# The mixers' norm of a hybrid decoder trunk: squares in fp32, summed over the channel chunks by VectorE, two bf16 parts for TensorE

**Profile.** The page is one execution under the profiler, slowest core; times in us unless marked ns, Lnnn a source line. Parts: engine busy times, 40 slices in busy tenths (PEclk is TensorE's granted clock), DMA queues, the critical chain, the costliest instruction groups (busy, mean ns, idle before and its releaser), DMA issues.

```text
span 4360.6 us, 75151 instructions; the slowest of 8 cores (4355.9 to 4361.3 us)
## 1 busy us (share of the span) xinstructions
PE 4265.4 (98%) x28848; PEld 2793.4 (64%) x28848; DVE 2493.7 (57%) x3162; ACT 1957.4 (45%) x2298; POOL 405.8 (9%) x900
## 2 busy tenths in 40 slices
PE   5999999999999999999999999999999999999997
PEld 3666666666666666666666666666666666666665
DVE  4556546637636645654663663664565466366463
ACT  4535534623633543453463363354355246336432
POOL 1100001100000000110000010111000001011100
PEclk9999999999999999999999999999999999999999
DMA  7665666565655656566655565556665555556566
GB/s 164 114 113 98 115 112 110 106 115 109 121 109 102 114 108 114 106 113 113 124 108 109 103 119 104 107 107 119 113 125 105 111 108 107 105 105 119 106 114 133
DMA packets 84159, 491.14 MB, mean 113 GB/s; under 512 B 12320, under 2 KB 23584, under 8 KB 39072
## 3 DMA queue, kind: packets, MB, share of 16 engines
q0 software_dynamic: 64512, 461.40, 58.0%
q1 hardware_dynamic: 19152, 24.51, 2.2%
q10 hardware_dynamic: 144, 0.43, 0.0%
HBM read 937.46 MB, written 12.97 MB: 218 GB/s over the span
## 4 chain that ended last, share of the span: by engine, by line
PE 89%; DVE 4%; ACT 3%; issue 2%; DMA 1%; DVEq 0%; ACTq 0%; POOL 0%; SPq 0%; POOLq 0%
PE psa L244 89%; DVE w L905 2%; ACT L557 1%; DVE w L959 1%; DMA x_sb<-xT 1%; ACT w L671 1%; ACT w L661 0%; DVE w L952 0%; DMA wmem<-W1r 0%; DVE x_sb L883 0%; DMA wmem<-W2r 0%; DVE x_sb L866 0%; ACT w L644 0%; DVE X L1016 0%; ACT w L577 0%
## 5 line engine op out<-in xcount | busy, mean ns | idle before, releaser
L244 PE MATMUL psa<-X,wmem 128*128 128x346 bf16 (+3 forms) x23808 | 3541.5, 310 | 20.7 <-DVE w L910 6.2
L244 PEld LDWEIGHTS psa<-X,wmem 128*128 128x128 bf16 x23808 | 2301.0, 97 | 1238.1 <-issue 37.4
L244 PE MATMUL psa<-zz,wmem 128*128 128x346 bf16 (+1 forms) x4224 | 641.4, 311 | 0.0
L244 PEld LDWEIGHTS psa<-zz,wmem 128*128 128x128 bf16 x4224 | 413.3, 98 | 209.2
L781 ACT ACTIVATE w<-w 128x692 f32<-128x692 f32 (+1 forms) x264 | 206.2, 781 | 617.4 <-DVE w L1055 387.3
L557 ACT ACT_TABLE_LOAD x326 | 418.3, 1283 | 7.2 <-PEq L40 1.5
L995 DVE TENSOR_TENSOR w<-w,psa 128x692 f32<-128x692 f32 (+1 forms) x96 | 84.2, 877 | 494.8 <-PE psa L244 494.8
L1052 DVE SCALAR_TENSOR_TENSOR w<-psa,vecs_sb,w 128x692 f32<-128x692 f32 (+1 forms) x264 | 247.9, 939 | 176.6 <-ACT w L794 175.8
L1042 DVE TENSOR_TENSOR zz<-w,psa 128x692 bf16<-128x692 f32 (+1 forms) x264 | 231.5, 877 | 185.7 <-ACT w L781 183.8
L794 ACT ACTIVATE w<-psa,vecs_sb 128x692 f32<-128x692 f32 (+1 forms) x264 | 245.4, 929 | 162.5 <-PE psa L244 160.1
L905 DVE SCALAR_TENSOR_TENSOR w<-psa,vecs_sb,w 128x692 f32<-128x692 f32 (+1 forms) x288 | 269.8, 937 | 49.8 <-ACT w L603 28.9
(11 more groups left out here) (106 smaller groups left out, 2329.7 us busy)
## 6 DMA issues: line engine op xcount, KB each, us to landing
wmem<-W5r POOLq DMA_DIRECT2D x132, 1024.0 KB, 8.9
wmem<-W1r POOLq DMA_DIRECT2D x96, 1280.0 KB, 11.3
wmem<-W2r POOLq DMA_DIRECT2D x96, 1024.0 KB, 8.7
wmem<-W6r POOLq DMA_DIRECT2D x96, 704.0 KB, 8.8
wmem<-W3r POOLq DMA_DIRECT2D x24, 1024.0 KB, 8.6
x_sb<-xT SPq DMA_DIRECT2D x2, 2768.0 KB, 30.7
yT<-x_sb SPq DMA_DIRECT2D x4, 1384.0 KB, 10.3
x_sb<-xT SPq DMA_DIRECT2D x4, 696.0 KB, 31.0
```

The source lines that it names most:

```text
L244: ins = t.matmul(psa[:, bank, 0:n], ws[k], xs[k], start=(start and k == 0), stop=(stop and k == len(ws) - 1))
```

**Old kernel.**

- three timed runs: 4649.17 us median, 4362.89 lowest, 5205.0 highest
- the profiled execution: 4363.12 us, its cores 4355.9 to 4361.3 us
- granted TensorE clock of the cores: 0.997 to 0.998
- PE (TensorE matmul): busy 4265.4 us, 98% of the span, 28848 matmuls
- PEld (TensorE weight load): busy 2793.4 us, 64%
- DVE (VectorE): busy 2493.7 us, 57%
- ACT (ScalarE): busy 1957.4 us, 45%
- POOL (GpSimd): busy 405.8 us, 9%
- DMA: 491.14 MB at a mean of 113 GB/s; HBM read at 218 GB/s

**Task.**

```python
def _rmsnorm(x, g):
    xf = x.astype(jnp.float32)
    y = xf * lax.rsqrt(jnp.mean(xf * xf, axis=-1, keepdims=True) + EPS)
    return (y * g.astype(jnp.float32)).astype(x.dtype)

def _layer(x, ...):
    hn = _rmsnorm(x, norm_mix)
    proj = hn @ w_in                                  # (B,T,D_IN)
    ...
    x = x + (sigmoid(g_A) * y_a + sigmoid(g_B) * y_b) @ w_o
    hf = _rmsnorm(x, norm_ffn)
    ...
    x = x + (jax.nn.silu(uc) * (hf @ ffn_w_gate)) @ ffn_w_down
```

**Patch.** ScalarE now squares one chunk j of x over both halves of the tokens (692 or 696 wide) and writes it in fp32: chunk 0 into the accumulator W[5], the others in turn into W[4] and W[6]. The eight squares stand in pairs behind the sigmoids of m = 1, 2, 3 and 4. VectorE adds chunks 1 to 7 to the accumulator, in fp32, at the head of its work on m = 1 (one add) and m = 2, 3 and 4 (two adds each). At the head of m = 5 it splits the total into a bf16 part and the bf16 rest. Behind m = 5 TensorE multiplies the two parts by the matrix of 1/1024, once for each half of the tokens, into the two banks of one pair, and ScalarE copies both out at once. The place behind m = 2 and its copy are gone. The norm ahead of the ConvFFN, the first norm and the final norm of groups 1 and 2 are untouched.

```diff
--- before.py
+++ after.py
@@ -134,6 +134,11 @@
 
         SIGA, SIGB = [W[1], W[3]], [W[2], W[0]]
 
+
+        acc = W[5]
+        parts = [W[4][:].bitcast(BF16)[:, k * WN:(k + 1) * WN] for k in range(2)]
+        SQ = [W[4], W[6]]
+
         def sqn(h, w):
             return W[4 + h][:].bitcast(BF16)[:, 0:4 * w].rearrange("p (c n) -> p c n", c=4)
 
@@ -165,6 +170,7 @@
         a_sa, a_sb = sem("a_sa"), sem("a_sb")
         a_t0f, a_silu, a_stf = sem("a_t0f"), sem("a_silu"), sem("a_stf")
 
+        v_acc, v_hi, v_lo = sem("v_acc"), sem("v_hi"), sem("v_lo")
         v_const, v_pre, v_tab = sem("v_const"), sem("v_pre"), sem("v_tab")
         v_h1, v_h2, v_y = sem("v_h1"), sem("v_h2"), sem("v_y")
         v_cx, v_cxs, v_ua, v_ca, v_cas, v_ya = (
@@ -406,8 +412,8 @@
                         t.wait_ge(a_sa, N8 + 1)
                     else:
                         t.wait_ge(v_ma, N8 + m)
-                        if m == 3 or m == 6:
-                            t.wait_ge(a_cs, 2 * U + m // 3)
+                        if m == 6:
+                            t.wait_ge(a_cs, U + 1)
                     pair(0, [Ws[m][:, k, 0, :] for k in range(DC)], ya, w, p_ya)
                     if m == 0:
                         t.wait_ge(a_sb, N8 + 1)
@@ -422,11 +428,14 @@
                     if m + 1 < DC:
                         merge_in(m + 1)
                     merge_out(m)
-                    if m == 2 or m == 5:
-
-                        t.wait_ge(a_sq1, 4 * U + 2 * (m // 3) + 2)
+                    if m == 5:
+
+                        t.wait_ge(v_hi, U + 1)
+                        t.wait_ge(v_lo, U + 1)
                         t.wait_ge(v_ma, N8 + m + 1)
-                        sums(0, sqn(0, w2), sqn(1, w2), w2, p_s1)
+                        for lt in range(2):
+                            group(lt, [ones_bf[:]] * 2, [p[:, lt * w2:(lt + 1) * w2] for p in parts], w2,
+                                  p_s1 if lt else None)
 
 
                 W3 = []
@@ -696,31 +705,31 @@
                 g2 = (g + 1) % NG
                 w2 = width(g2)
 
-                def sq_next(lt):
-                    c0, c1 = cols(g2, lt)
-                    if lt == 0:
+                def sq_next(j):
+                    if j == 0:
                         if U < 2:
                             a.wait_ge(d_xg[U], 16)
                         else:
                             a.wait_ge(v_xd, 8 * (U - 1))
-                        a.wait_ge(v_H, N8 + 8)
                         a.wait_ge(v_B2, N8 + 8)
-                    else:
-                        a.wait_ge(p_s1, 2 * U + 1)
-                    for h in range(2):
-                        a.activation(sqn(h, w2), x_sb[:, 4 * h:4 * h + 4, c0:c1], AF.Square).then_inc(a_sq1, 1)
-
-                def sums_out(lt):
-                    a.wait_ge(p_s1, 2 * U + lt + 1)
-                    if lt == 0:
+                    elif j == 1:
                         a.wait_ge(v_yb, N8 + 8)
                         a.wait_ge(g_h, N8 + 8)
-                    a.copy(rsn[:, lt * w2:(lt + 1) * w2], psa[:, 0, 0:w2]).then_inc(a_cs, 1)
+                    elif j == 2:
+                        a.wait_ge(v_H, N8 + 8)
+                    else:
+                        a.wait_ge(v_acc, 7 * U + j - 2)
+                    c0, _ = cols(g2, 0)
+                    a.activation((SQ[j % 2] if j else acc)[:, 0:2 * w2],
+                                 x_sb[:, j, c0:c0 + 2 * w2], AF.Square).then_inc(a_sq1, 1)
+
+                def sums_out():
+                    a.wait_ge(p_s1, U + 1)
+                    a.wait_ge(v_acc, 7 * U + 7)
+                    a.copy(v2(rsn[:, 0:2 * w2]), PSP(0, w2)).then_inc(a_cs, 1)
 
                 for m in range(DC):
                     i = N8 + m
-                    if m == 4:
-                        sums_out(0)
                     a.wait_ge(p_ma, i + 1)
                     if m == 0:
                         a.wait_ge(v_ya, N8 + 8)
@@ -737,16 +746,15 @@
                         a.wait_ge(v_yb, N8 + 8)
                     a.activation(v2(SIGB[m % 2][:, 0:n2]), PSP(pb, w), AF.Sigmoid,
                                  bias=vt(l, V_BG + 8 + m)).then_inc(a_sb, 1)
-                    if m == 1:
-                        sq_next(0)
-                    elif m == 4:
-                        sq_next(1)
+                    if 1 <= m <= 4:
+                        sq_next(2 * m - 2)
+                        sq_next(2 * m - 1)
                     elif m == 6:
-                        sums_out(1)
+                        sums_out()
 
 
                 table("natural_log_exp_and_others")
-                a.wait_ge(a_cs, 2 * U + 2)
+                a.wait_ge(a_cs, U + 1)
                 rstd(rsn[:, 0:2 * w2], rsn[:, 0:2 * w2], a_ln1, U + 1, a_rs1)
 
                 def sq_out(lt, j):
@@ -987,8 +995,27 @@
                             down_add(U - 1, c if c < SKIP else c - 1, 3, xd0 + ndown(c))
 
 
+                w2 = width((g + 1) % NG)
+
+                def sum_next(j):
+                    v.wait_ge(a_sq1, 8 * U + j + 1)
+                    if j > 1:
+                        v.wait_ge(v_acc, 7 * U + j - 1)
+                    v.tensor_tensor(acc[:, 0:2 * w2], acc[:, 0:2 * w2], SQ[j % 2][:, 0:2 * w2], ALU.add).then_inc(v_acc, 1)
+
                 for m in range(DC):
                     i = N8 + m
+                    if m == 1:
+                        sum_next(1)
+                    elif 2 <= m <= 4:
+                        sum_next(2 * m - 2)
+                        sum_next(2 * m - 1)
+                    elif m == 5:
+                        v.wait_ge(v_acc, 7 * U + 7)
+                        v.tensor_copy(parts[0][:, 0:2 * w2], acc[:, 0:2 * w2]).then_inc(v_hi, 1)
+                        v.wait_ge(v_hi, U + 1)
+                        v.tensor_tensor(parts[1][:, 0:2 * w2], acc[:, 0:2 * w2], parts[0][:, 0:2 * w2],
+                                        ALU.subtract).then_inc(v_lo, 1)
                     A, B = SIGA[m % 2], SIGB[m % 2]
                     v.wait_ge(a_sa, i + 1)
                     v.wait_ge(p_ya, i + 1)
```

**After the run.** Change in run time: -0.49%.

The changed kernel takes 4342.36 us (median of 6 runs, 4339.67 lowest) against 4363.58 us for the kernel before (median of 6). The ratio is 0.9951, with a 95% interval of 0.9934 to 0.9968: 21 us or 0.5% less. The profiled execution took 4341.13 us, its cores 4333.8 to 4339.6 us at a granted clock of 0.997 to 0.998, as before.

The account below looks back on a forecast made before the run. TensorE was taken to bound the merge stage and the rest; 28.6 us of norm matmuls removed less 7.1 us returned gave 21.4 us, so 4363.1 - 21.4 = 4341.7 us, predicted as 4342 us, range 4335 to 4352 us.

Parts of the forecast that it names:

- The price of a norm matmul: Merge stage on TensorE: a group of eight holds PE 1.19 us, 0.149 us a matmul; 28.6 us go, 7.1 us return.
- The path: Merge stage: TensorE bounds it, its matmuls following without waits, so the whole 21.4 us difference lies on the path.
- Squares of one chunk in fp32: ScalarE in each unit: eight of about 0.78 us replace four of 1.35 us, 6.2 us against 5.4 us.
- the wider copy: ScalarE, after the norm matmuls: under 1 us, hidden behind the next two gate projections, 32 matmuls or 4.7 us.
- VectorE's added work: Merge stage: seven adds of 0.88 us and two split instructions of at most 0.88 us, 7.9 us a unit.
- the room on VectorE: Ahead of a product of branch A: 5.19 us idle, at most 1.8 us used in any one m, 3.4 us stay.
- way to a slower kernel: Handshakes delay the bank-freeing product 1.5 us beyond slack in four chunks a unit: PE loses 72 us, about 4414 us.

**Why the prediction was right.**

The forecast was 4342 us, from 4363.1 - 21.4; 4342.36 us was measured, 0.9951 of the kernel before (0.9934 to 0.9968).

- **The main cause.** 144 of the 192 norm matmuls between the units left TensorE's path: 28848 matmuls became 28704, PE is busy for 21.3 us less on the slowest core, and that core's span fell from 4361.3 to 4339.6 us. With 16 norm matmuls a unit put back into the changed kernel, and all else of the change kept, the kernel before and it took the same (ratio 1.0001, 0.9989 to 1.0012). With the matmul count alone taken down in the kernel before, and no adds on VectorE, cores 4 to 7, at a granted clock of 0.997, had a median span of 4335.8 us, against 4336.1 us for the same cores of the changed kernel and 4358.4 us for those of the kernel before. So the count alone accounts for the gain.

- **The price of a norm matmul.** The prediction took 0.149 us from a group of eight that held PE for 1.19 us. In the changed kernel four hold it for 0.58 us (0.145 each), and with 16 in one place they hold it for 2.35 us (0.147 each). 1.77 us a unit came off, 21.2 us in all, against 21.4 forecast.

- **The path.** It was argued that TensorE bounds the stage and that whatever leaves it shows up in the span. The chain that ended last has PE at 89% before and after, and TensorE waits for the same lines, the first norm (36.8 and 36.4 us in total) and the conv's taps; none of the merge stage has appeared.

- **ScalarE.** Squares of one chunk in fp32 were taken as 0.78 us each, from squares with bf16 output; they took 0.769 us. The squares took 0.6 us more in a unit, where the forecast had 0.8 us (69.1 against 62.3 us in all), and the wider copy 0.74 us, where it had under 1 us. No wait of TensorE for any of it appeared.

- **VectorE's added work.** Forecast: seven adds of 0.88 us and a split of at most 0.88 us twice. Measured: 0.875 us an add, 0.514 us for the first part and 0.879 us for the rest. No run shows a price for it: the idle time ahead of the product of branch A fell from 5.19 to 3.42 us (3.4 forecast), and the parts were ready 5.85 us before TensorE asked (some 6 forecast). The Trainium skill, in "VectorE: DVE Perf Modes", "The perf-mode tier table (the rule you actually need)", says that an fp32 copy inside SBUF runs at two elements a cycle and an fp32 two-tensor op at one; the 514 ns of the copy to bf16 beside the 879 ns of the subtraction, on equal shapes, are in line with it.

- **The step that missed: the room on VectorE.** The prediction said that of VectorE's idle time 3.4 us stay in a chunk, those ahead of the product of branch A, and its way to a slower kernel, a delay of that product by 1.5 us beyond its slack, gave the slack no figure. The room is larger in two ways. Another 1.47 us of idle time lies between the two products of a chunk: five more adds (4.8 us) in each of three chunks of the changed kernel, beyond the 3.4 us, left the time unchanged (ratio 0.9949, 0.9925 to 0.9973). And TensorE asks for the product of branch A only before branch A of the next chunk: with ten more adds (9.7 us) the first such product came 6.1 us late and TensorE waited 0.22 us for it. That kernel's span was 136.4 us longer. About 115 us of them are the added work beyond VectorE's idle time, which TensorE had to wait for; most of the rest is matmuls that ran slower behind the last of these waits in a unit. The missed step made no difference here, because the change used 1.8 us of that room in a chunk.

Open: whether a smaller cost of the moved work, under about 4 us in the whole kernel, exists. The median span of cores 4 to 7 in one and the same kernel goes from 4335.3 to 4339.2 us over four executions, and no run here could tell less.

**What to carry to other kernels.**

Where one engine runs through a stage without a gap, price a change in that stage by what leaves or joins that engine, by the count of its instructions and the time between their starts, and price the work moved to another engine by that engine's idle time in the same stretch. Add up all the idle gaps of a round (here 4.9 us in a chunk, and not 3.4) and look at when the bounding engine truly asks for each result (here 5.9 us later than it came): the gap ahead of one instruction is a lower bound of the room. A sum over chunks by matmuls with a constant matrix can shrink to the matmuls for the partitions alone, if the sum over chunks is done elsewhere first, and here this was worth 0.5%, since these norm matmuls were only 16 of some 2,400 matmuls in a unit (28848 in 12).

**What the runs showed of the hardware.**

- With ten more adds on VectorE in three chunks of a unit, TensorE waited 4.41 us in the middle of a stage that else keeps it busy, and its clock was lower behind the wait. The granted clock was 1.00 before it, 0.50 (the 1.2 GHz level) for the 5.0 us measured behind it, then 0.98 to 1.00; the 64 matmuls behind the wait took 12.06 us instead of 9.55 us. The Trainium skill, in "TensorE: Matmul & The Clock Gate", "What's actually happening", describes a gate with these two levels that is set by how busy TensorE has been of late; this trace agrees.

- The slower matmuls cost time only where TensorE was the one that set the pace. Behind that wait VectorE had no gap up to the next product, and the 2.5 us more only shortened TensorE's next wait. Behind the last wait of a unit nothing hid them: where its 32 matmuls took 6.4 to 6.6 us in place of 4.86 us, the stage ended 11.0 to 11.4 us late, and else 9.5 to 9.7 us.

- An fp32 subtraction of two 128 x 692 operands took 879 ns on VectorE and a copy from fp32 to bf16 of the same shape 514 ns; the output type (fp32 at 875 ns, bf16 at 879 ns) made next to no difference to the two-tensor operations.
